# Page lookup, list merge and bias of the sample's key selection in another order, and one gate behind the offsets

**Trace summary.** One profiled execution on the slowest core, in us unless ns is written; L12 is line 12 of the kernel. 1 busy time (PEld: TensorE's weight loads), 2 busy tenths in 40 slices (PEclk: granted clock), 3 DMA queues, 4 the chain that ended last, 5 costly groups with the idle time before them and its releaser, 6 DMA issues.

```text
span 1460.9 us, 19243 instructions
## 1 busy us (share of the span) xinstructions
PE 1306.8 (89%) x7452; PEld 806.5 (55%) x7452; DVE 705.7 (48%) x1362; ACT 451.9 (31%) x932; POOL 560.8 (38%) x519
## 2 busy tenths in 40 slices
PE   5699999689888887779999999998979899999986
PEld 5614777467634433436566646887855454554432
DVE  2409999998846776645600022434432222222215
ACT  1550144354143445684544321223111111111110
POOL 1300086879377677730045540000023343444420
PEclk9999999889989998889999998999889999999998
DMA  7601212113266677731145645038129999999945
GB/s 264 239 3 58 61 58 84 32 61 119 87 188 193 188 202 208 209 103 44 58 140 178 206 128 185 29 94 325 44 74 419 385 416 420 372 405 418 412 169 196
DMA packets 87897, 272.97 MB, mean 187 GB/s; under 512 B 17303, under 2 KB 49767, under 8 KB 76855
## 3 DMA queue, kind: packets, MB, share of 16 engines
q1 hardware_dynamic: 49776, 157.25, 28.2%
q0 software_dynamic: 35552, 111.22, 24.0%
q10 hardware_dynamic: 2479, 3.27, 0.7%
HBM read 292.55 MB, written 22.98 MB: 216 GB/s over the span
## 4 chain that ended last, share of the span: by engine, by line
PE 55%; DVE 19%; DMA 9%; POOL 7%; ACT 5%; issue 4%; ACTq 0%; SPq 0%; POOLq 0%; DVEq 0%
PE ps L1360 9%; PE ps L1021 7%; PE ps L1209 5%; PE ps L1384 5%; PE ps L1027 5%; DVE arena L1791 5%; DVE arena L1790 4%; DVE arena L1792 4%; PE ps L1217 4%; DMA arena<-scr_x,arena 3%; PE ps L1061 2%; POOL arena L931 2%; PE ps L1096 2%; PE ps L1078 2%; POOL arena L921 2%
## 5 line engine op out<-in xcount | busy, mean ns | idle before, releaser
L1021 PE MATMUL ps<-arena 128*128 128x288 f32 (+4 forms) x1216 | 314.7, 425 | 13.4 <-ACT arena L1584 12.8
L1021 PEld LDWEIGHTS ps<-arena 128*128 128x128 f32 (+1 forms) x1216 | 228.7, 200 | 96.8 <-issue 30.2
L921 POOL DMA_INDIRECT arena<-in_cache_k,arena x128 | 124.5, 973 | 188.1 <-PE ps L1061 143.6
L1360 PE MATMUL ps<-arena 128*64 128x256 f32 x1568 | 192.3, 388 | 4.4 <-DMA arena<-in_w_gu 2.0
L1360 PEld LDWEIGHTS ps<-arena 128*64 128x64 f32 x1568 | 110.1, 139 | 83.9 <-issue 28.4
L931 POOL DMA_INDIRECT arena<-in_cache_v,arena x128 | 129.0, 1008 | 63.6 <-issue 36.9
L1458 ACT ACTIVATE arena<-ps 128x256 f32<-128x256 f32 (+6 forms) x144 | 59.9, 420 | 234.6 <-PE ps L1209 62.0
L970 POOL DMA_INDIRECT arena<-scr_x,arena x49 | 49.7, 1014 | 184.4 <-DVE arena L2161 169.8
L977 POOL DMA_INDIRECT scr_ypair<-arena x49 | 50.4, 1030 | 181.4 <-ACT arena L1723 173.9
L1027 PE MATMUL ps<-arena 128*128 128x256 f32 (+4 forms) x544 | 106.4, 359 | 2.6 <-ACT arena L1593 1.2
L1384 PE MATMUL ps<-arena 128*64 128x512 f32 x392 | 98.2, 623 | 11.3 <-DMA arena<-in_w_dn,arena 11.3
(11 more groups left out here) (333 smaller groups left out, 1742.5 us busy)
## 6 DMA issues: line engine op xcount, KB each, us to landing
arena<-in_w_gu SPq DMA_DIRECT2D x32, 2048.0 KB, 13.0
arena<-in_w_dn SPq DMA_DIRECT2D x32, 1024.0 KB, 15.4
arena<-in_w_in SPq DMA_DIRECT2D x20, 1024.0 KB, 5.6
arena<-in_w_o SPq DMA_DIRECT2D x4, 1024.0 KB, 5.5
arena<-in_w_pg SPq DMA_DIRECT2D x4, 1024.0 KB, 9.1
arena<-scr_ypair SPq DMA_DIRECT2D x4, 1024.0 KB, 7.9
arena<-in_x_prompt SPq DMA_DIRECT2D x4, 512.0 KB, 8.0
scr_h<-arena SPq DMA_DIRECT2D x4, 512.0 KB, 4.9
```

The source lines that it names most:

```text
L921: pl.indirect_dma_start(kunit[:, 2 * j + t, :], None, I["cache_k"], bass.IndirectOffsetOnAxis(ap=offs[:, t, n:n + 1], axis=0)).then_inc(k_ ...
L1021: mm = nc.tensor.matmul(out, w[:, k], hT[:, k, a:b], start=(k == 0), stop=(k == KC - 1))
L1360: mm = nc.tensor.matmul(PS[2 + p % 2][64 * half:64 * half + 64, 0:2 * P], xT[:, p % 3, j, 64 * h:64 * h + 64], w[:, k, half, :], start=(k ...
```

**Timings so far.**

| what | us or share |
|---|---|
| median of three executions | 1461.29 (1459.88 to 1474.29) |
| profiled execution, its own time | 1462.78 |
| its span in the trace | 1460.9 |
| TensorE (PE) busy | 1306.8, 89% |
| VectorE (DVE) busy | 705.7, 48% |
| ScalarE (ACT) busy | 451.9, 31% |
| GpSimd (POOL) busy | 560.8, 38% |
| chain that ended last | PE 55%, DVE 19%, DMA 9%, POOL 7%, ACT 5%, issue 4% |

**Reference program.**

```
def sparse_attention_sample(q, k_new, v_new, qi, ki_new, wi, cache_k, cache_v, cache_kidx, page_table, layer):
    ki_past = cache_kidx[layer, page_table].reshape(B, past, IDX_DIM)
    ki_all = jnp.concatenate([ki_past, ki_new.astype(ki_past.dtype)], axis=1)
    idx, valid = select_keys(indexer_scores(qi, wi, ki_all), q_pos, topk)      # topk = 256 of 4104
    is_past = idx < past
    phys = jnp.take_along_axis(page_table, (pidx // page).reshape(B, -1), axis=1).reshape(pidx.shape)
    off = pidx % page
    kg = jnp.where(sel, cache_k[layer, phys, off], gather_rows(k_new, nidx))
    vg = jnp.where(sel, cache_v[layer, phys, off], gather_rows(v_new, nidx))
    return attend_selected(q, kg, vg, valid)

def token_mixing(...):
    glu = a_glu * jax.nn.sigmoid(b_glu)
    c = jax.nn.silu(layer_norm(causal_depthwise_conv(buf, conv_w, conv_b), lnc_g, lnc_b))
    gc = jax.nn.sigmoid(g_c + b_gate[:D_MODEL])
    mix = (gc * conv_branch + ga * attn_branch) @ w_o
```

**Change tried.** GpSimd looks up the last chunk of pages ahead of the gated products of channels 2 and 3. VectorE merges values and keys before it waits for the looked-up rows, merges the rows, and signals `lists_ready` there; the key merge's end, the new keys and the bias follow and signal `bias_ready`, for which the first logits on TensorE and the first key copies on ScalarE wait. Three gates instead of four stand ahead of `offs` in TensorE's order, and one more behind it. The convolution's products are spread evenly over the jobs ahead of `offs` instead of one per 2.1 us of their estimated cost.

```diff
+GATES = [[("gcP", g, c), ("gcS", g, c)] for g in range(4) for c in range(2)]
...
-    for g in range(2, 4):
-        for c in range(2):
-            jobs += [("gcP", g, c), ("gcS", g, c)]
+    jobs = [job for gate in GATES[3:] for job in gate]
...
-    for g in range(2):
-        for c in range(2):
-            jobs += [("gcP", g, c), ("gcS", g, c)]
+    jobs += [job for gate in GATES[:3] for job in gate]
     jobs += [("offs",)]
...
-for _j in RINGED[NUM[("bP", 1, 0)]:NUM[("offs",)]]:
-    _due += cost(_j) / 2.1
+_beside = RINGED[NUM[("bP", 1, 0)]:NUM[("offs",)]]
+_pace = sum(cost(_j) for _j in _beside) / (PCONV * CW + 0.5)
+for _j in _beside:
+    _due += cost(_j) / _pace
...
-            for c in range(0, CC, 2):
+            for c in range(PCONV):
                 gated(c)
-                gated(c + 1)
-                if c == 0:
-                    physical_rows(0)
-                if c < PCONV:
-                    conv(c)
-                    conv(c + 1)
+            physical_rows(0)
+            for c in range(PCONV):
+                conv(c)
             physical_rows(3)
+            for c in range(PCONV, CC):
+                gated(c)
...
+                    pe.wait_ge(bias_ready, 1)      # first logits
...
+                else:
+                    act.wait_ge(bias_ready, 1)     # first key copies
...
-            dve.wait_ge(row_ready, len(CHUNKS))
-            step(V.scalar_tensor_tensor(row, row, float(PG), L[6], ALU.mult, ALU.add))
-
             V.tensor_copy(v1, vals[NS:P, ::-1])
-            V.tensor_copy(k1, key[NS:P, ::-1])
-            step(V.tensor_copy(rodd, row[NS:P, ::-1]))
+            step(V.tensor_copy(k1, key[NS:P, ::-1]))
...
             step(V.tensor_tensor(c0, c0, c1, ALU.add))
-            V.tensor_tensor(k0, k0, k1, ALU.subtract)
+            dve.wait_ge(row_ready, len(CHUNKS))
+            step(V.scalar_tensor_tensor(row, row, float(PG), L[6], ALU.mult, ALU.add))
+            step(V.tensor_copy(rodd, row[NS:P, ::-1]))
             step(V.tensor_tensor(reven, reven, rodd, ALU.subtract))
-            V.tensor_tensor(k0, k0, c0, ALU.mult)
             step(V.tensor_tensor(reven, reven, c0, ALU.mult))
-            V.tensor_tensor(k0, k0, k1, ALU.add)
-            step(V.tensor_tensor(L[6][0:NS], reven, rodd, ALU.add))
+            V.tensor_tensor(rodd, reven, rodd, ALU.add).then_inc(lists_ready, 1)
+            step(V.tensor_tensor(k0, k0, k1, ALU.subtract))
+            step(V.tensor_tensor(k0, k0, c0, ALU.mult))
+            step(V.tensor_tensor(k0, k0, k1, ALU.add))
...
-            V.tensor_scalar(own, own, 1.0, -FAR, ALU.subtract, ALU.mult).then_inc(lists_ready, 1)
+            V.tensor_scalar(own, own, 1.0, -FAR, ALU.subtract, ALU.mult).then_inc(bias_ready, 1)
```

More of the change, by code:

```diff
@@ L152, in prompt_jobs @@
 def prompt_jobs():
-    jobs = []
-    for g in range(2, 4):
-        for c in range(2):
-            jobs += [("gcP", g, c), ("gcS", g, c)]
+    jobs = [job for gate in GATES[3:] for job in gate]
     jobs += [("ncS",), ("ncP",)]
```

**Forecast.** The prediction saw a three-engine chain at the selection's end, then gathers issued almost without pause. Offsets 12.0 us sooner, against an extra group of some 20 us for 11, gave nothing to 12 us; it took 5: 1456 us, range 1447 to 1464.

**Effect.** About level: a run takes 0.5% more time than it did.

The changed kernel takes 1472.28 us (median of 41 executions, 1466.98 to 1476.64) against 1464.76 us of the kernel before (median of 41); the ratio is 1.005, 95% interval 1.0039 to 1.0061. Its profiled execution took 1466.52 us, with a span of 1464.7 us.

The account below looks back on a forecast made before the run.

Parts of the forecast that it names:

- GpSimd's lookup of the pages starts 3.2 us sooner: At the selection's end, GpSimd starts on the last mask at about 359.2 instead of 362.36; the lookup ends near 364.5.
- Behind the lookup stand 2.2 us, so the offsets start near 366.9, 12.0 us sooner: Only the row merge, five short VectorE operations of some 2.2 us, separates the lookup from the offsets' matmul, before at 378.89.
- TensorE reaches the offsets around 352 and waits some 15 us; the last add on GpSimd ends near 357: Ahead of the offsets, spreading ScalarE's products keeps TensorE from its 12.81 us wait for about two jobs more, so it runs ahead.
- One gate of 7.8 us moves behind the offsets, so TensorE stands 4.2 us further on: On TensorE, offsets 12.0 us sooner with one 7.8 us gate moved behind them leave it 4.2 us further on.
- One more group comes into the stretch, 20 us there against 11 us taken from later: Behind the offsets, the extra gate brings about one more sample group: some 20 us by gathers, 11 us of TensorE work from later.
- So the gain lies between nothing and 12 us: For the whole kernel, sample groups starting 12 us sooner against the extra group bound the gain; 5 us was taken.
- The way to end slower: TensorE idles more, its clock sinks, 1468 us: Behind the offsets, gathers hold up denser groups and the 0.88 clock sinks, eating the gain and 7 us more; no separate chance.

**Why the prediction was wrong.**

The main cause: the change gained 9.1 us at the offsets (the short matmul that turns the row numbers, for which GpSimd's gathers wait) and gave it back behind them, through the schedule that came along with it: one gate (two matmul jobs, 7.8 us of TensorE) stands behind the offsets instead of ahead of them, where TensorE now idles for 18.7 us, and one more sample group (four sample tokens with their gathers) stands in the stretch where the gathers set the pace. With this gate and this group back in their old places and all else as changed the kernel took 1456.7 us, 0.9944 of before. From there, only bringing the group forward cost 13.5 us (1470.2 us, on another chip; uncertain by some 4 us), and only moving the gate behind the offsets cost 9.0 us (1465.7 us); the change has both and takes 1472.3 us (1469.3 us when run again beside the kernel with the group alone).

The two don't add up. From the offsets to the transposes of the attention's output, at 889 us before and 890 us after, the traces have 511.6 us with neither, 519.9 with the gate, 518.9 with the group, and 520.4 and 522.6 with both. A gate costs 9.8 us when the groups stand as before and 2.1 us with the denser groups (from the offsets to the end of the fourth group: 125.9, 135.7, 127.4 and 129.5 us with neither, the gate, the group, both). That TensorE waits there anyway is the likely reason, and it was not tested by itself.

- **GpSimd's lookup of the pages starts 3.2 us sooner.** It held: 2.13 us behind the start of VectorE's last mask instead of 5.32 us.
- **Behind the lookup stand 2.2 us, so the offsets start near 366.9, 12.0 us sooner.** The size was off. They started at 369.82, 9.1 us sooner. Between the lookup's end (365.03) and the offsets lie 4.8 us. VectorE started on the rows 0.8 us after that end, as its own merge of the values had taken until 365.81 beside GpSimd's lookup (one copy took 1.35 us instead of 0.28); and two of the five operations behind took 1.20 and 1.37 us instead of 0.42, while GpSimd ran the gated products that now stand beside them. All six profiled executions with this order show these durations, and 12.56 to 12.58 us from the start of VectorE's last mask to the offsets, against 21.85 before. No run moved GpSimd's work away, so that it is the cause rests on the times.
- **TensorE reaches the offsets around 352 and waits some 15 us; the last add on GpSimd ends near 357.** It held: TensorE had nothing to do from 351.1 on and waited 18.7 us, the adds ended at 356.7. Putting the products back to their old jobs split this wait into one of 12.8 us and one of 3.4 us and left the time at 1471.7 us.
- **One gate of 7.8 us moves behind the offsets, so TensorE stands 4.2 us further on.** With 9.1 us in place of 12.0, 1.3 us were left. The forecast subtracted the gate, and then took its gain from the 12 us of an earlier start of the groups, without the gate.
- **One more group comes into the stretch, 20 us there against 11 us taken from later.** The mechanism was right and both sizes were low: 21.7 us more between the fourth group's end and the first group that ends among the last gates, 16.3 us less from there to the transposes. The place was read wrongly: between 379 and 440 us GpSimd was busy for 38.34 of 61 us, which is not gathers almost without pause; they came without pause from some 500 to 620 us, and the group cost its time between 500 and 650 us.
- **So the gain lies between nothing and 12 us.** This is the step that failed. The forecast's own terms gave 12.0 minus 20 plus 11, a gain of 3 us, and with the 7.8 us of the gate, which this sum left out, a loss of 4.8 us. As measured they are 9.1 at the offsets, minus 5.3 from there to the fourth group's end, minus 21.7, plus 16.3: a loss of 1.6 us at 890 us, in the profiled pair. The lower bound of nothing had no row behind it.
- **The way to end slower: TensorE idles more, its clock sinks, 1468 us.** It was put outside the range, and came near in size: 7 us slower than the 1461.3 us that the forecast counted from (three executions), where 7.5 us were measured; 41 executions of the kernel before gave 1464.8 us, so 3.5 us of the miss are the starting point. Its reason was half shown. TensorE idled more. In the profiled pair its clock did not sink: 0.947 over both spans, 0.89 from 379 to 440 us after 0.88, and 0.89 from 560 to 620 us after 0.83. But over all executions the mean clock was lower: a median of 0.944 in 43 executions of the change, against 0.9475 and 0.949 in 14 and 23 of the kernel before.

Why a group costs over 20 us between 500 and 650 us is read from the rows, and no run isolated the reason. Six groups took 127.1 to 128.4 us there in the three kernels with the groups in their old places, seven took 150.2 to 152.6 us in the others. A group needs 16 gathers. Busy time by engine (PE, PEld, DVE, ACT, POOL), then clock, DMA share and GB/s, the kernel before:

```profile
560.00:620.00 60.00, 44.91 (x319) 24.11 (x317) 40.70 (x109) 40.07 (x88) 45.67 (x48) 0.83 0.72 207
...
800.00:860.00 60.00, 59.39 (x339) 34.68 (x341) 7.77 (x17) 20.19 (x37) 27.56 (x29) 1.00 0.58 177
```

From 560 to 620 us GpSimd issued 48 gathers in 60 us, before and after the change alike, one every 1.25 us (0.95 us and 0.30 us until the next). That is 20.0 us a group, while TensorE was busy for 44.9 of 60 us. Among the last gates TensorE was busy for 59.4 of 60 us (800 to 860 us), so there TensorE's own work sets the pace, and a group costs TensorE's time for it.

What stays open: the profiled pair shows 3.8 us, of which 1.6 us stand at 890 us; the medians show 7.5 us. A second profiled execution of the change stood 5.0 us behind before at that point (893.5 against 888.6). The profiled executions also differ by up to 4 us ahead of the offsets, where VectorE's and GpSimd's work is the same (the offsets of the kernels with the new order came at 367.3 to 371.2 us). For the group alone the medians show 13.5 us and the two traces 14.8 us, of which 7.3 us lie between the offsets and the transposes, 3.6 us behind and 3.9 us ahead of them in code that is the same. So that the old places give the gain back is shown; how the loss divides between gate and group is shown only roughly. The first profiled execution of the change had a mean clock of 0.947 and the second one 0.941, against the median of 0.944, and the first was the shorter one; whether the lower clock of most executions comes from the denser order or from the longer wait wasn't shown.

**What to carry to other kernels.**

When a wait is shortened, look at what the freed engine does before it: here TensorE idled 18.7 us ahead of a signal, and work that could fill that hole had been moved behind it. Where an order is computed from cost estimates, compare the whole order before and after, since a job moved across a boundary changed the place of jobs that the diff doesn't name. And a unit of work costs what the limit of its stretch makes of it: a sample group cost 21.7 us where the gathers set the pace, by the rows, and gave back 16.3 us where TensorE did.

**What the runs showed of the hardware.**

Some of VectorE's short operations grew when GpSimd worked beside them: the same 64 x 256 TENSOR_TENSOR took 0.42 us with GpSimd idle (before) and 1.37 us beside a 128 x 512 TENSOR_TENSOR of GpSimd, and a 64 x 256 COPY took 0.28 us and 1.35 us. The operations of 1.20 and 1.37 us started 0.35 us behind one of GpSimd's and ended 0.28 us behind its end, while one that started 0.11 us ahead of GpSimd's kept its 0.42 us. The Trainium skill, "VectorE: DVE Perf Modes", section "Two Vector instructions with no wait between them", says that an operation with two SBUF tensor inputs reads the second one, and one in a 2-port perf mode its first, through a read interface "shared with GpSimd"; the durations of the operations with two inputs agree with that, and in which mode the COPY ran no trace shows. The signal that was meant to come early was made late by 1.7 us through these two operations (1.20 and 1.37 against 0.42 each), which stand in VectorE's order just where GpSimd has its own work again.

A long idle time of TensorE cost no more behind it than a short one. The same 80 matmuls behind the offsets, before and after:

```profile
379.26 21.69 PE L1021 MATMUL ps<-arena 128*128 128x288 f32 x80
...
370.20 21.39 PE L1018 MATMUL ps<-arena 128*128 128x288 f32 x80
```

They took 21.69 us after 4.94 us of waiting and 21.39 us after 18.72 us; in the other kernels it was 21.36 us after 3.42 us, 21.73 to 22.61 us after 10.7 to 12.7 us, and 21.74 us after 18.39 us. The granted clock stood at 0.50, the 1.2 GHz level, in both at the offsets: from 377 to 383 us before, and up to 373 us after. Busy time by engine of the changed kernel while TensorE had nothing to do:

```profile
355.00:367.00 12.00, 0.00 (x0) 0.00 (x0) 11.72 (x14) 0.00 (x0) 10.24 (x12) 0.50 0.00 0
```

The wait of 18.72 us itself was not free: it is the time that the moved gate could have had. With the gate back in it the wait was 10.99 us and the kernel took 1456.7 us.
